# A two-block transformer kernel on one core: the top-k selection moved into the loop over head pairs, and PSUM banks taken in turn

## The chip, the cores and the metric

The kernel runs on one core of a Trainium2 chip. The metric is the device time of one execution in microseconds (us), lower being better. Engines work side by side and meet at semaphores: TensorE (PE) does matrix products and transposes into PSUM, VectorE (DVE), ScalarE (ACT) and GpSimd (POOL) do the rest, SyncE (SP) only issues transfers from DRAM. Each engine runs its own instructions in the order in which they are written. PSUM has 8 banks of 128 x 512 float32 values.

## The reference, cut to what matters

Two blocks of two layers each work on x of 256 tokens x 1024. The change is in the mixer of the first block's two layers (l = 0, 1), and its bank assignment also touches the one softmax attention of the second block (layer 3). The mixer has 8 latent-attention heads ("MLA") and 8 heads that see only selected keys ("DSA"):

```python
proj = h @ w_in
qa, kva, kr, dq, dk, dv, iq, ik, iw = jnp.split(proj, SPLIT_POINTS, axis=-1)
out_a = mla_group(qa, kva, kr, ...)          # heads 0 to 7, all earlier keys
out_b = dsa_group(dq, dk, dv, iq, ik, iw, slopes, n_keep)   # heads 8 to 15
mix = concatenate([out_a, out_b]) @ w_o
x = layer_norm(ALPHA * x + mix)
x = layer_norm(ALPHA * x + grouped_moe(x))   # 16 experts, top 2
```

In `dsa_group` an indexer of 8 small heads gives each query a score for each key, and the 64 keys with the highest scores (`n_keep = 256 // 4`) are kept: softmax heads 8 to 15 see those alone. The latent heads need qa and kva divided by their RMS, an up projection to q, k and v, and a rotation of 32 of the 96 columns of q and k.

## The kernel before, in words

`plan()` lists, before anything is built, every use of a weight slot (`load`) and of a PSUM bank (`job`), in program order. A ring (`Ring.take`) gives each job the next bank, unless a bank is named (`bank=`), which does not move the ring on. The engines' programs look up the bank of a job by its name: `reuse` makes TensorE wait until all earlier users of the bank are drained, `done` and `produced` pass a filled bank on, `drained` and `evacuated` a freed one.

The mixer of a layer runs like this. TensorE computes the projections "ikdk", "iq", "dviw", "a", then eight indexer heads, then "b", "c", the sums of squares "ms", and "d", "e" (the queries of DSA). ScalarE takes each out of PSUM, with relu for the indexer heads. VectorE adds the indexer heads into `work` (L1132), and then makes the selection: 8 rounds (`TOPK // 8`) in which `max` finds the 8 highest values of each row (L1138) and `match_replace` overwrites them in `work` (L1142), for the two query tiles of 128 x 128 and 128 x 256. Two more operations (L1144, L1145) make of it `msel`, the mask that DSA heads add to their scores. Only then does VectorE take the reciprocal of `rstd` and multiply the latents (L1148 to L1150), rotate kr and q, and copy krT into all heads of kT (L1184). TensorE goes on with the q projection once the latents are there (`latents`), transposes krT (L1659), computes kn0 to kn3 and v0, v1, and transposes q (qT0 to qT3, L1677). ScalarE copies qT0 and qT2, VectorE qT1 and qT3 (L1188).

Then comes the loop over head pairs (`heads` on TensorE, `softmax_heads` on ScalarE, `normalise` on GpSimd, a loop in `mixer` on VectorE). Pairs 0 to 3 are MLA, pairs 4 to 7 DSA. A pair p goes through: S(2p), S(2p+1), the scores (TensorE, L1684 for MLA, L1687 for DSA, L2033 in layer 3); scaled, masked and with the row maximum into `prob` (VectorE, L1103, `msel` for DSA); exponentials with row sums (ScalarE, L795); reciprocals of the sums (VectorE, L1112); normalising (GpSimd, L685); the transposes T(2p), T(2p+1) (TensorE, L1582); their copies to `probT` (VectorE, L1120); O(p), the product with the values (TensorE, L1574); its copy to `mixT` (ScalarE, L756). TensorE's turn p has S of pair p, O of pair p-3 and T of pair p-2; ScalarE's turn p has the exponentials of pair p and the copy of O(p-4); VectorE's turn p has the scores of pair p, the reciprocals of pair p-1 and the T copies of pair p-2. `prob` holds 6 heads, so the scores of head k wait for T(k-6).

In this loop the banks are named: S in banks 0 to 3, T in 4 and 5, O in 6 and 7. After it `project_out` multiplies by `w_o` (L1541, y00 to y11), a layer norm follows, and the experts, whose weights stream through 12 slots and one extra; most loads of the first expert pair wait for y11, which frees the slots of `w_o`. Layer 3 uses the same `plan_heads`, `heads`, `softmax_heads` and `normalise` for its 16 heads, with its own VectorE loop and no selection.

Of the kernel before, what the change touches and what calls it, by code (L numbers as in the profile page):

```python
# [26 lines left out]
T = 256  # L27
NT = T // P
# [5 lines left out]
NEG = -1.0e30  # L34
PICKED = -3.0e38
# [134 lines left out]
def plan():  # L170
# [17 lines left out]
    for l in range(DEPTH):  # L188
# [5 lines left out]
        for n in ["ikdk", "iq", "dviw", "rep", "a"] + [f"idx{h}" for h in range(IDX_HEADS)] + ["b", "c", "ms", "d", "e",  # L194
                  "q00", "q01", "q10", "q11", "krT", "kn0", "kn1", "kn2", "kn3", "v0", "v1", "qT0", "qT1", "qT2", "qT3"]:
            job(l, n)
# [101 lines left out]
def plan_heads(job, l, heads):  # L298

    for p in range(heads // 2 + 3):  # L300
        if p < heads // 2:
            for k in (2 * p, 2 * p + 1):
                job(l, f"S{k}", bank=k % 4)
        if p >= 3:
            job(l, f"O{p - 3}", bank=6 + p % 2)
        if 0 <= p - 2 < heads // 2:
            for k in (2 * p - 4, 2 * p - 3):
                job(l, f"T{k}", bank=4 + k % 2)

# [10 lines left out]
def build(nc, io, out):  # L320
    W, J, freed, order = plan()
    with ExitStack() as ctx:
# [172 lines left out]
        def drained(ins, name):  # L495
            ins.then_inc(bank_free[J[name].place], 1)
# [247 lines left out]
        def _(act):  # L744
# [41 lines left out]

            def softmax_heads(l, heads, probs, probsT, outT, sink=False):
                for p in range(heads // 2 + 4):
                    for k in (2 * p, 2 * p + 1) if p < heads // 2 else ():
                        evacuated(act, (l, f"S{k}"))  # L790
                        if sink:
                            nc.scalar.activation(sinkexp[:, k, :], negmax[:, k, :], ACT.Exp, bias=sinks[:, 0, k:k + 1])
                        for t in range(NT):
                            w = probs[:, k % 6, K0[t]:K0[t] + KEYS[t]]
                            last = nc.scalar.activation(w, w, ACT.Exp, bias=negmax[:, k, t:t + 1], scale=-1.0, accum_out=rowsum[:, k, t:t + 1])  # L795
                        if k % 2:
                            last.then_inc(sem("exp_done"), 1)
                    if 0 <= p - 4:
                        b = produced(act, (l, f"O{p - 4}"))
                        drained(copy(outT[:, p - 4, :], b[:, 0:T]), (l, f"O{p - 4}"))  # L800

            def mixer(l):
# [50 lines left out]
                for t in range(NT):  # L853
                    b = produced(act, (l, f"v{t}"))
                    drained(copy(A["v_tok"][:, t, :], b[:, :]), (l, f"v{t}"))
                for j in (0, 2):
                    b = produced(act, (l, f"qT{j}"))
                    drained(copy(A["qT"][0:QK, 2 * j:2 * j + 2, :], b[0:QK, :].rearrange("p (c n) -> p c n", c=2)), (l, f"qT{j}"))
                softmax_heads(l, 2 * HEADS, A["prob"], A["probT"], A["mixT"])

# [207 lines left out]
        def _(dve):  # L1068
# [53 lines left out]
            def mixer(l):  # L1122
# [12 lines left out]

                for _ in range(TOPK // 8):
                    for t in range(NT):
                        last = V.max(A["top8"][:, t, :], work[:, K0[t]:K0[t] + KEYS[t]])  # L1138
                    link(last)
                    for t in range(NT):  # L1140
                        c = slice(K0[t], K0[t] + KEYS[t])
                        last = V.match_replace(work[:, c], A["top8"][:, t, :], work[:, c], PICKED)  # L1142
                    link(last)
                link(V.tensor_scalar(work, work, PICKED / 2, 1.0, ALU.is_lt, ALU.subtract))  # L1144
                link(V.scalar_tensor_tensor(A["msel"], work, -NEG, negdist, ALU.mult, ALU.add))  # L1145

                evacuated(dve, (l, "ms"))
# [37 lines left out]
                pr = A["prob"]  # L1185
                for j in (1, 3):
                    b = produced(dve, (l, f"qT{j}"))
                    drained(V.tensor_copy(A["qT"][0:QK, 2 * j:2 * j + 2, :], b[0:QK, :].rearrange("p (c n) -> p c n", c=2)), (l, f"qT{j}"))  # L1188
                for p in range(HEADS + 2):
# [5 lines left out]
                    if 1 <= p <= HEADS:  # L1195
                        reciprocals(l, p - 1)
                    if p >= 2:
                        copy_probs(l, p - 2, A["probT"])

            def route(l):  # L1200
# [334 lines left out]
        def _(pe):  # L1535
# [57 lines left out]
            def mixer(l):  # L1593
# [58 lines left out]
                for t in range(NT):  # L1652
                    for h in range(2):
                        b = reuse(pe, (l, f"q{t}{h}"))
                        done(product(b[:, 0:384], lambda c: A["qaT"][:, c, tok(t)], lambda c: slot(us[h], 3, 384)[:, c, :], 3), (l, f"q{t}{h}"))
                b = reuse(pe, (l, "krT"))
                pe.wait_ge(sem("kr_roped"), l + 1)
                for t in range(NT):
                    last = nc.tensor.transpose(b[0:QK, tok(t)], A["kr_tok"][:, t, :], ident[:, :])  # L1659
                done(last, (l, "krT"))  # L1660
                uk = slot(loaded(pe, (l, "uk")), 2, 512)
# [7 lines left out]
                for t in range(NT):  # L1669
                    b = reuse(pe, (l, f"v{t}"))  # L1670
                    done(product(b[:, :], lambda c: A["kvaT"][:, c, tok(t)], lambda c: uv[:, c, :], 2), (l, f"v{t}"))
                pe.wait_ge(sem("q_roped"), l + 1)
                for j in range(4):
# [391 lines left out]
```

## Time and profile before

| what | before |
|---|---|
| median of 3 runs | 1525.27 us (1521.59 to 1526.5) |
| profiled execution, device time | 1521.59 us |
| its span, first to last instruction | 1519.8 us |
| mean granted TensorE clock | 0.957 |
| TensorE busy | 1359.2 us, 89% |
| VectorE busy | 704.3 us, 46% |
| ScalarE busy | 506.0 us, 33% |
| GpSimd busy | 120.7 us, 8% |
| loop over head pairs to out projection, layer 0 | 98.86 to 127.29 us |
| the same, layer 1 | 500.89 to 529.25 us |
| the same, layer 3 | 1253.66 to 1284.75 us |

Times in rows are microseconds from the start of the span, unless marked ns. An idle time in brackets stands before the instruction of its row, with the engine, tile and line that ended it. Names of tiles have their buffer numbers left out; `arena` holds most of the mixer's tiles, `bank` is PSUM. The granted clock is a share of TensorE's full speed.

### The profile page before, as it was taken

The page shows a single profiled execution, that of the slowest core. Times are in us where ns is not written, and L with a number is a line of the kernel's source. Part 1 is how long each engine was busy: PE and PEld are TensorE (multiplying, and loading weights), DVE is VectorE, ACT ScalarE, POOL GpSimd, SP SyncE. Part 2 cuts the span into 40 slices and gives each one's busy share as a digit, 9 for nine tenths or more (in the row PEclk, how much of TensorE's full clock was granted, in tenths as well). Part 3 has the DMA queues.
Part 4 walks back from the last instruction along what each step waited for, and adds up shares of the span by engine and source line. Part 5 has one row for each costly group of instructions (what it writes and reads, how often), then busy time and mean ns, then how long its engine had stood idle before and what let it go on. Part 6 is the DMA issues. An engine that isn't in the chain of part 4 may idle for free.

```text
span 1519.8 us, 19678 instructions
## 1 busy us (share of the span) xinstructions
PE 1359.2 (89%) x7728; PEld 958.8 (63%) x7728; DVE 704.3 (46%) x1339; ACT 506.0 (33%) x929; POOL 120.7 (8%) x135
## 2 busy tenths in 40 slices
PE   6998699998699887999886989789999797899997
PEld 3864544443367545443334988469998694599985
DVE  0643411111416542121116489478776716387766
ACT  1352211111122521111113422326755426166553
POOL 1011000000000300000002045030000003000000
PEclk9999799999899998999997999899999899999999
DMA  9430399999935125999998524945675430455650
GB/s 322 180 139 28 149 423 421 421 421 421 373 121 222 56 105 239 422 421 421 422 421 282 178 77 121 180 142 168 198 256 190 159 139 1 138 163 168 229 186 28
DMA packets 128049, 347.72 MB, mean 229 GB/s; under 512 B 8208, under 2 KB 84262, under 8 KB 103396
## 3 DMA queue, kind: packets, MB, share of 16 engines
q1 hardware_dynamic: 122576, 330.19, 57.7%
q0 software_dynamic: 4528, 15.84, 4.4%
q8 instruction: 53, 0.87, 0.2%
q10 hardware_dynamic: 868, 0.63, 0.2%
q14 instruction: 24, 0.20, 0.0%
HBM read 342.44 MB, written 4.19 MB: 228 GB/s over the span
## 4 chain that ended last, share of the span: by engine, by line
PE 74%; DMA 14%; DVE 7%; ACT 3%; issue 2%; POOL 0%; SPq 0%; DVEq 0%; ACTq 0%
PE bank L1541 17%; DMA slot<-in_w_up 13%; PE bank L1732 9%; PE bank L1872 7%; PE bank L1873 7%; PE bank L1874 7%; PE bank L1742 4%; PE bank L1993 2%; PE bank L1995 2%; PE bank L1997 2%; PE bank L1907 2%; PE bank L1753 2%; ACT arena L795 1%; DVE res L1089 1%; DVE x_tok L1092 1%
## 5 line engine op out<-in xcount | busy, mean ns | idle before, releaser
L1872 PE MATMUL bank<-x_high,w_high 128*128 128x256 f32 x912 | 262.8, 288 | 2.3 <-DVE x_low L1339 2.3
L1873 PE MATMUL bank<-x_low,w_high 128*128 128x256 f32 x912 | 261.9, 287 | 0.0
L1874 PE MATMUL bank<-x_high,w_low 128*128 128x256 f32 x912 | 261.7, 287 | 0.0
L1732 PE MATMUL bank<-slot,arena 128*64 128x512 f32 x1024 | 227.5, 594 | 29.3 <-DMA slot<-in_w_up 16.4
L756 ACT ACTIVATE w_high<-slot 128x1024 fp32r<-128x1024 f32 x174 | 174.3, 1051 | 179.3 <-PE bank L1874 96.7
L1732 PEld LDWEIGHTS bank<-slot,arena 128*64 128x64 f32 x1024 | 77.9, 137 | 175.4 <-issue 175.4
L1872 PEld LDWEIGHTS bank<-x_high,w_high 128*128 128x128 f32 x912 | 179.2, 196 | 4.4 <-issue 4.3
L1873 PEld LDWEIGHTS bank<-x_low,w_high 128*128 128x128 f32 x912 | 179.2, 197 | 0.0
L1874 PEld LDWEIGHTS bank<-x_high,w_low 128*128 128x128 f32 x912 | 179.0, 196 | 0.0
L756 ACT ACTIVATE arena<-bank 128x512 f32<-128x512 f32 (+6 forms) x136 | 69.5, 519 | 251.9 <-PE bank L1789 95.5
L1541 PE MATMUL bank<-slot,arena 128*128 128x512 f32 (+1 forms) x320 | 137.6, 590 | 4.6 <-ACT arena L756 3.5
L1437 DVE TENSOR_TENSOR w_low<-slot,w_high 128x1024 fp32r<-128x1024 f32 x88 | 103.8, 1221 | 59.5 <-ACT w_high L756 59.1
L1275 DVE TENSOR_TENSOR arena<-arena,bank 128x512 f32<-128x512 f32 x16 | 11.0, 688 | 237.8 <-PE bank L1732 237.8
L1742 PE MATMUL bank<-slot,arena 128*64 128x512 f32 x512 | 113.4, 595 | 0.5
L1541 PEld LDWEIGHTS bank<-slot,arena 128*128 128x128 f32 x320 | 61.7, 194 | 76.7 <-issue 70.8
L1283 DVE SCALAR_TENSOR_TENSOR y_low<-bank,slot_gates,y_high 128x512 fp32r<-128x512 f32 x32 | 24.0, 751 | 138.3 <-ACT y_high L885 137.5
L1541 PE MATMUL bank<-xT,slot 128*128 128x256 f32 x384 | 84.8, 381 | 0.0
L1541 PEld LDWEIGHTS bank<-xT,slot 128*128 128x128 f32 x384 | 72.5, 190 | 11.8 <-issue 2.1
L1742 PEld LDWEIGHTS bank<-slot,arena 128*64 128x64 f32 x512 | 35.4, 137 | 65.0 <-issue 63.8
L1446 DVE TENSOR_TENSOR w_low<-slot,w_high 128x1024 fp32r<-128x1024 f32 x44 | 51.9, 1221 | 43.0 <-ACT w_high L756 43.0
L871 ACT ACTIVATE arena<-bank 128x512 f32<-128x512 f32 x16 | 9.6, 597 | 174.0 <-PE bank L1732 174.0
L1553 PE MATMUL bank<-ident,x_tok 128*128 128x128 f32 x128 | 25.6, 366 | 46.6 <-DVE x_tok L1092 40.4
(274 smaller groups left out, 1935.8 us busy)
## 6 DMA issues: line engine op xcount, KB each, us to landing
slot<-in_w_gate SPq DMA_DIRECT2D x64, 1024.0 KB, 19.3
slot<-in_w_up SPq DMA_DIRECT2D x64, 1024.0 KB, 20.9
slot<-in_w_down SPq DMA_DIRECT2D x64, 1024.0 KB, 21.3
slot<-in_ffn_w_in SPq DMA_DIRECT2D x44, 1024.0 KB, 7.5
slot<-in_ffn_w_out SPq DMA_DIRECT2D x22, 1024.0 KB, 5.0
slot<-in_hgrn_w_in SPq DMA_DIRECT2D x16, 1024.0 KB, 6.5
slot<-in_w_in SPq DMA_DIRECT2D x10, 1024.0 KB, 11.3
slot<-in_w_o SPq DMA_DIRECT2D x8, 1024.0 KB, 7.0
```

The source lines that it names most:

```text
L756: return nc.scalar.activation(dst, src, ACT.Copy)
L1437: V.tensor_tensor(w_low[c][:, ab, :, :], raw[:, :, P * c:P * (c + 1)], w_high[c][:, ab, :, :].bitcast(F32), ALU.subtract)\
L1446: V.tensor_tensor(flat(w_low[i % 2])[:, half], raw[:, half], flat(w_high[i % 2])[:, half].bitcast(F32), ALU.subtract).then_inc(sem("split" ...
L1541: last = mm(dst, lhs(c), rhs(c), start=(c == 0), stop=(c == n - 1))
L1732: last = mm(banks_gu["gu".index(m)][rows, :], xe[:, 4 * half + c, rows], ws[e][:, c, :], start=(half == 0 and c == 0), stop=(half == 1 and ...
L1742: last = mm(out[rows, :], B["actT"][:, c, rows], slot(W[(l, f"w{e}{c // 2}{names}")], 2, 1024)[:, c % 2, 512 * h:512 * (h + 1)], start=(c ...
L1753: last = mm(b[:, T * i:T * (i + 1)], x[:, t, tok(2 * n + i)], onehot[:, t, 4 * CAP * j:4 * CAP * (j + 1)], start=(k == 0), stop=(k == len( ...
L1872: mm(dst, high[:, k, :], x_high[:, k, :], start=(k == 0), stop=False)
L1873: mm(dst, high[:, k, :], x_low[:, k, :], start=False, stop=False)
L1874: last = mm(dst, low[:, k, :], x_high[:, k, :], start=False, stop=(k == KD - 1))
L1907: last = mm(b[:, tok(h)], k[:, 4 * s + h, tok(t)], q[:, 4 * s + h, tok(t)], start=True, stop=True)
L1993: mm(bs[t][h][:, :], gh[:, k, tok(t)], high[:, k, 512 * h:512 * (h + 1)], start=first, stop=False)
```

## The change

It has four parts. The selection's eight rounds become a function `pick_eight`, called twice in each of VectorE's turns 0 to 3, behind the scores and reciprocals, and the two operations that make `msel` stand at the end of turn 3. The transposes of krT move behind v0 and v1 on TensorE and in the plan. The copies of qT1 and qT3, and in the loop those of T0 to T7, move from VectorE to ScalarE, where they stand behind the copy of O(p-4) in each turn. And the loop's jobs no longer name their banks, so that S, O and T take the ring's banks in program order, in layers 0, 1 and 3.

```diff
@@ plan
-                  "q00", "q01", "q10", "q11", "krT", "kn0", "kn1", "kn2", "kn3", "v0", "v1", "qT0", "qT1", "qT2", "qT3"]:
+                  "q00", "q01", "q10", "q11", "kn0", "kn1", "kn2", "kn3", "v0", "v1", "krT", "qT0", "qT1", "qT2", "qT3"]:
@@ plan_heads
         if p < heads // 2:
-            for k in (2 * p, 2 * p + 1):
-                job(l, f"S{k}", bank=k % 4)
+            job(l, f"S{2 * p}")
+            job(l, f"S{2 * p + 1}")
         if p >= 3:
-            job(l, f"O{p - 3}", bank=6 + p % 2)
+            job(l, f"O{p - 3}")
         if 0 <= p - 2 < heads // 2:
-            for k in (2 * p - 4, 2 * p - 3):
-                job(l, f"T{k}", bank=4 + k % 2)
+            job(l, f"T{2 * p - 4}")
+            job(l, f"T{2 * p - 3}")
@@ scalar: softmax_heads
-            def softmax_heads(l, heads, probs, probsT, outT, sink=False):
+            def softmax_heads(l, heads, probs, probsT, outT, sink=False, copied_here=0):
...
                         drained(copy(outT[:, p - 4, :], b[:, 0:T]), (l, f"O{p - 4}"))
+                    for k in (2 * p - 4, 2 * p - 3):
+                        if 0 <= k < copied_here:
+                            b = produced(act, (l, f"T{k}"))
+                            if k >= 4:
+                                produced(act, (l, f"O{k // 2 - 2}"))
+                            drained(copy(probsT[:, k % 4, :], b[:, 0:NK]), (l, f"T{k}"))
@@ scalar: mixer
-                for j in (0, 2):
+                for j in range(4):
...
-                softmax_heads(l, 2 * HEADS, A["prob"], A["probT"], A["mixT"])
+                softmax_heads(l, 2 * HEADS, A["prob"], A["probT"], A["mixT"], copied_here=HEADS)
@@ vector: mixer
-                for _ in range(TOPK // 8):
-                    for t in range(NT):
-                        last = V.max(A["top8"][:, t, :], work[:, K0[t]:K0[t] + KEYS[t]])
-                    link(last)
-                    for t in range(NT):
-                        c = slice(K0[t], K0[t] + KEYS[t])
-                        last = V.match_replace(work[:, c], A["top8"][:, t, :], work[:, c], PICKED)
-                    link(last)
-                link(V.tensor_scalar(work, work, PICKED / 2, 1.0, ALU.is_lt, ALU.subtract))
-                link(V.scalar_tensor_tensor(A["msel"], work, -NEG, negdist, ALU.mult, ALU.add))
-
...
-                for j in (1, 3):
-                    b = produced(dve, (l, f"qT{j}"))
-                    drained(V.tensor_copy(A["qT"][0:QK, 2 * j:2 * j + 2, :], b[0:QK, :].rearrange("p (c n) -> p c n", c=2)), (l, f"qT{j}"))
+                def pick_eight():
+
+                    for t in range(NT):
+                        last = V.max(A["top8"][:, t, :], work[:, K0[t]:K0[t] + KEYS[t]])
+                    link(last)
+                    for t in range(NT):
+                        c = slice(K0[t], K0[t] + KEYS[t])
+                        last = V.match_replace(work[:, c], A["top8"][:, t, :], work[:, c], PICKED)
+                    link(last)
+
                 for p in range(HEADS + 2):
...
                     if 1 <= p <= HEADS:
                         reciprocals(l, p - 1)
-                    if p >= 2:
+                    if HEADS // 2 <= p - 2:
                         copy_probs(l, p - 2, A["probT"])
+                    if p < HEADS // 2:
+                        pick_eight()
+                        pick_eight()
+                    if p == HEADS // 2 - 1:
+                        link(V.tensor_scalar(work, work, PICKED / 2, 1.0, ALU.is_lt, ALU.subtract))
+                        link(V.scalar_tensor_tensor(A["msel"], work, -NEG, negdist, ALU.mult, ALU.add))
@@ tensor: mixer
-                b = reuse(pe, (l, "krT"))
-                pe.wait_ge(sem("kr_roped"), l + 1)
-                for t in range(NT):
-                    last = nc.tensor.transpose(b[0:QK, tok(t)], A["kr_tok"][:, t, :], ident[:, :])
-                done(last, (l, "krT"))
                 uk = slot(loaded(pe, (l, "uk")), 2, 512)
...
                     done(product(b[:, :], lambda c: A["kvaT"][:, c, tok(t)], lambda c: uv[:, c, :], 2), (l, f"v{t}"))
+                b = reuse(pe, (l, "krT"))
+                pe.wait_ge(sem("kr_roped"), l + 1)
+                for t in range(NT):
+                    last = nc.tensor.transpose(b[0:QK, tok(t)], A["kr_tok"][:, t, :], ident[:, :])
+                done(last, (l, "krT"))
                 pe.wait_ge(sem("q_roped"), l + 1)
```

## Rows read from the trace of the kernel before

**Rows 1.** The page: the chain that ended last, shares by engine.
```profile
PE 74%; DMA 14%; DVE 7%; ACT 3%; issue 2%; POOL 0%; SPq 0%; DVEq 0%; ACTq 0%
```

**Rows 2.** Windows: busy us (instructions) of each engine, then clock, transfer share, GB/s.
```profile
50.00:80.00 30.00, 29.07 (x131) 24.56 (x130) 22.71 (x73) 9.37 (x20) 0.00 (x0) 1.00 0.49 189
100.00:127.00 27.00, 21.21 (x202) 15.89 (x201) 18.54 (x88) 17.68 (x73) 12.84 (x16) 1.00 0.01 3
```

**Rows 3.** VectorE's timeline, layer 0, selection and latents: start us, us, instruction.
```profile
55.51 0.62 DVE L1138 MAX8 arena<-arena 128x8 f32<-128x128 f32 x2
...
67.01 0.36 DVE L1144 TENSOR_SCALAR arena<-arena 128x384 f32<-128x384 f32 x1
...
68.00 3.35 DVE L1148 RECIPROCAL arena<-arena 128x512 f32<-128x512 f32 x1
...
72.27 0.68 DVE L1150 TENSOR_TENSOR arena<-arena 128x512 f32<-128x512 f32 x1
```

**Rows 4.** TensorE's timeline, layer 0: q projection, first scores.
```profile
77.23 7.90 PE L1541 MATMUL bank<-slot,arena 128*128 128x384 f32 x24
...
98.86 4.17 PE L1684 MATMUL bank<-arena 96*128 96x128 f32 x24 [1.08 <-DVE arena L1188]
```

**Rows 5.** VectorE, layer 0, into and in the loop; last, copies of T grouped.
```profile
88.71 2.29 DVE L1184 COPY arena<-bank 32x2048 f32<-32x2048 f32 x1
...
97.82 0.69 DVE L1188 COPY arena<-bank 96x512 f32<-96x512 f32 x1 [0.19 <-PE bank L1677]
100.02 0.29 DVE L1103 CUSTOM_DVE_ANT_0 arena<-bank,tables 128x128 f32<-128x128 f32 x1 [1.51 <-PE bank L1684]
...
109.19 0.29 DVE L1103 CUSTOM_DVE_ANT_0 arena<-bank,arena 128x128 f32<-128x128 f32 x1 [0.15 <-PE bank L1687]
...
110.31 0.17 DVE L1112 RECIPROCAL rinv<-rowsum 128x4 f32<-128x4 f32 x1
...
117.18 0.29 DVE L1103 CUSTOM_DVE_ANT_0 arena<-bank,arena 128x128 f32<-128x128 f32 x1 [0.15 <-PE bank L1687]
...
L1120 DVE COPY arena<-bank 128x384 f32<-128x384 f32 x16 | 8.2, 552 | 5.0 <-PE bank L1582 4.8
```

**Rows 6.** ScalarE's timeline, layer 0: copies of v1 and qT0.
```profile
96.07 1.08 ACT L756 ACTIVATE arena<-bank 128x512 f32<-128x512 f32 x2 [1.12 <-PE bank L1541]
```

**Rows 7.** TensorE's timeline: the loop in layer 0, and both out projections.
```profile
108.24 0.93 PE L1687 MATMUL bank<-arena 64*128 64x128 f32 x8
...
112.05 0.88 PE L1574 MATMUL bank<-arena 128*64 128x128 f32 x12 [0.33 <-ACT arena L756]
112.86 0.87 PE L1582 MATMUL bank<-ident,arena 128*128 128x128 f32 x6
...
125.16 0.88 PE L1574 MATMUL bank<-arena 128*64 128x128 f32 x12 [0.88 <-DVE arena L1120]
127.29 27.70 PE L1541 MATMUL bank<-slot,arena 128*128 128x512 f32 x64 [1.25 <-ACT arena L756]
...
529.25 29.40 PE L1541 MATMUL bank<-slot,arena 128*128 128x512 f32 x64 [1.18 <-ACT arena L756]
```

**Rows 8.** GB/s of the page's 40 slices (38 us each), and one window.
```profile
GB/s 322 180 139 28 149 423 421 421 421 421 373 121 222 56 105 239 422 421 421 422 421 282 178 77 121 180 142 168 198 256 190 159 139 1 138 163 168 229 186 28
...
380.00:390.00 10.00, 7.37 (x36) 2.59 (x34) 0.00 (x0) 0.60 (x1) 0.00 (x0) 1.00 1.02 424
```

**Rows 9.** Layer 3: TensorE, the clock's window, VectorE's scores.
```profile
1259.88 1.54 PE L1582 MATMUL bank<-ident,arena 128*128 128x128 f32 x6 [2.67 <-POOL arena L685]
...
1260.00:1262.00 2.00, 2.00 (x12) 1.67 (x14) 1.32 (x4) 1.98 (x10) 1.61 (x2) 0.50 0.00 0
...
1268.99 0.88 PE L1574 MATMUL bank<-arena 128*64 128x128 f32 x12 [0.64 <-ACT arena L756]
...
1265.64 0.35 DVE L1103 CUSTOM_DVE_ANT_0 arena<-bank,arena,sinks 128x128 f32<-128x128 f32 x1
...
1274.31 0.35 DVE L1103 CUSTOM_DVE_ANT_0 arena<-bank,arena,sinks 128x128 f32<-128x128 f32 x1
```

## The prediction

> **What bounds the kernel now.** I read the page first, then the windows, then the timelines of VectorE, TensorE and ScalarE around the selection and around the loop over head pairs. The page says that the chain that ended last is mostly TensorE's, then transfers, with VectorE holding a small share [rows 1]. So the question is where VectorE's selection (8 rounds of two maxima and two replacements in each layer) lies beside TensorE work, and where it doesn't.
>
> From 50 to 80 us TensorE is busy 29.07 of 30 us [rows 2]. The selection runs there: the first maximum starts at 55.51 and the line behind the eighth round at 67.01, so a round is (67.01 - 55.51) / 8 = 1.44 us. The two closing operations reach to 68.00. The products with rstd, which TensorE needs next, end at 72.27 + 0.68 = 72.95 [rows 3]. TensorE needs them for the q projection, which it starts at 77.23 with no idle time before it [rows 4]. So the selection is hidden in the kernel before, with 77.23 - 72.95 = 4.3 us to spare. Nothing is won by having the latents earlier: what ends last there is TensorE's own work.
>
> The loop over head pairs is different: of the 27 us from 100 to 127, TensorE is busy 21.21, VectorE 18.54, ScalarE 17.68 [rows 2]. There a chain goes around through VectorE, ScalarE, GpSimd and TensorE, and no engine has much slack.
>
> **The selection in the loop.** Scores of pair 0 start at 100.02 on VectorE and those of pair 4 at 109.19 [rows 5]: four pairs take 9.2 us. After the change VectorE, which runs in order, does for the same four pairs the scores and reciprocals, 110.31 + 0.17 - 109.19 = 1.29 us each [rows 5], 4 x 1.29 = 5.2; eight rounds, 8 x 1.44 = 11.5; the closing operations, 68.00 - 67.01 = 1.0 [rows 3]. That is 17.7 us. None of the T copies is left in it: 16 of them took 8.2 us [rows 5], and the half that belongs to T0 to T7, 4.1 us, goes to ScalarE. Pair 4 needs `msel`, and so can't pass the selection. Its scores start 17.7 - 9.2 = 8.5 us later.
>
> **The start of the loop.** The transposes of krT move behind v. They will end just ahead of 96, where ScalarE takes up v1 [rows 6]; VectorE's copy of them took 2.29 us [rows 5], so it ends near 98.2. All four qT copies are now ScalarE's. It did v1 and qT0 from 96.07 to 97.15, 0.54 us each [rows 6]; three more end near 98.8, where before the last ended at 97.82 + 0.69 = 98.51 [rows 5]. The scores on TensorE, at 98.86 before and released by that copy [rows 4], start 0.3 us later. If the krT copy were the last instead, it would be no more than that.
>
> **The banks.** Without fixed banks the loop takes them in turn, and a bank's last user is the one eight places back. In the order S, S, O, T, T the bank of S(2p) was that of O(p-5), from pair 5 on. ScalarE copies O(p-5) only in its turn p-1, behind the exponentials of pair p-1. Before, S(2p) had only to wait for S(2p-4). This closes a new circle, priced by pair 4: scores start at 109.19 [rows 5]; the O copy behind that pair's exponentials lets TensorE go on at 112.05; and from the first S matmul at 108.24 to VectorE's start at 109.19 are 0.95 us [rows 7]. That is 2.86 + 0.95 = 3.8 us a pair, where three pairs took 117.18 - 109.19 = 8.0 us, 2.66 each [rows 5]. Pairs 5, 6 and 7: 3 x (3.8 - 2.66) = 3.4 us. The other new predecessors (T by S, O by T) are done earlier in the engines' own order; I price them at nothing, and at 1 us a layer if that cover is gone.
>
> **The tail.** From the scores of pair 7 at 117.18 [rows 5] to the last O at 125.16 [rows 7] are 8.0 us. Part of it is a backlog, as the last pairs come 2.66 us apart or less and each goes through GpSimd for 12.84 / 8 = 1.6 us [rows 2] and then through all the others. With pairs 3.8 us apart that is thinner; I take 0.4 off, between nothing and 1. ScalarE's 8 more copies, about 0.5 us each by the half of 1.02 that VectorE needs for two, lie in its idle time of 27 - 17.68 = 9.3 us [rows 2].
>
> A layer then pays 8.5 + 0.3 + 3.4 - 0.4 = 11.8 us, two layers 23.6. It passes on in full: most of the next experts' weights are queued behind y11, and the transfers then run at 421 to 423 GB/s from 190 us to 380 us (the sixth slice of 38 us and the four after it [rows 8]). They can't begin sooner, so they don't swallow a delay.
>
> **The last attention, layer 3,** has no selection, but its banks change too. Scores of pairs 4 and 7 start at 1265.64 and 1274.31, 2.89 us a pair; ScalarE's O copy behind pair 4's exponentials lets TensorE go on at 1268.99, 3.35 after those scores' start [rows 9]. With 0.95 as above the circle is 4.3 us: 3 x (4.3 - 2.89) = 4.2, less 0.5 in the tail, 3.7 us.
>
> **The clock.** Where TensorE stood idle for 2.67 us in layer 3, its granted clock fell to 0.50, which is 1.2 of 2.4 GHz, and six T transposes took 1.54 us there [rows 9], against 0.87 at 112.86 in the same loop; in layer 1 the out projection took 29.40 us, against 27.70 in layer 0 [rows 7]. In the changed loop TensorE's 21.2 us of work are spread over nearly 40, with a hole of more than 4 us while VectorE does the rounds of pairs 0 and 1. A fall there is hidden behind VectorE. I add 1.7 us once, for layer 0's projection; the bounds are nothing and rival (b).
>
> Sum: 23.6 + 3.7 + 1.7 = 29.0 us. The profiled execution took 1521.59 (span 1519.8), so the same execution would take 1550.6. The median of before is 1525.27, 3.7 above that execution; with 29 on the median I predict 1554.
>
> **Rivals.** (a) The banks cost nothing, and the late pairs run as close as before. For it: the 0.33 us that TensorE waited for an O copy at 112.05 [rows 7] is all the wait such copies cost there. Against it: ScalarE's order, exponentials first. A layer then pays 8.5 + 0.3 - 0.4 = 8.4, and about 1 for T6 and T7, which come late for pair 6: 9.4; layer 3 pays nothing. 2 x 9.4 + 1.7 = 20.5, so 1546.
> (b) The clock falls in the late pairs as well and stays down into the projections. By the row at 0.50 a T pair takes 0.7 more; I take the same for S and O: 0.7 on each of three circles, three times in the tail, and 1.7 in the projection, 5.9 a layer. Twice that, less the 1.7 counted already, and 3 in layer 3: 29 + 11.8 - 1.7 + 3 = 42, so 1567. For it: TensorE's busy share falls to 21.2 / 40 = 53%. Against it: in the late pairs it is still 2.6 us of 3.8 (68%), and from 380 to 390 us, busy 7.37 of 10, TensorE kept 1.00 [rows 8]. The Trainium skill ("TensorE: Matmul & The Clock Gate", "What's actually happening") says that the array's clock is gated to half by how busy it has lately been; the fall at 1260 us agrees with that rule, and a thinner loop is then a cost of this change.
> (c) Not slower: the loop absorbs the rounds. VectorE has 27 - 18.54 = 8.5 us idle in the loop [rows 2], and 12.5 us of selection less 4.1 of copies are 8.4 us. If every idle microsecond were filled the price would be 0 and the time 1525. It decides if the idle time lies ahead of pair 4's scores. But there, of 9.2 us, scores with reciprocals take 5.2 and two pairs of T copies 2.0, so about 2 us are idle.
> (d) Half way: scores or copies of later pairs are so much quicker behind the selection that half the 23.6 us come back, 1542 less what layer 3 doesn't pay, about 1539.
>
> **How the numbers follow.** The forecast has 0.68 (its own range 1547 to 1561: 1 us a layer for the banks, up to 1 for the tail, the clock from 0 to twice my term), (a) 0.12, (b) 0.12, (c) 0.04, (d) 0.04. 1540 to 1566 leaves out (c), (d), the upper half of (b) and a little of the forecast's edges, less than 2 in 10. A measurement tells this kernel from no change from about 0.3%, 4.6 us. Only (c) lies within that or below: faster 0.02, same 0.02, slower 0.96.
>
> **What would show it.** The rounds stand between the scores of pairs 0 to 3, with 4.2 us from pair to pair; pair 4 starts near 118; the pairs after it are 3.8 us apart, each S released by ScalarE's O copy; layer 0's out projection starts near 139 instead of 127.29; layer 3's pairs 5 to 7 are 4.3 us apart; TensorE wins nothing from 60 to 100 us. I am wrong if pair 4 starts much before 118, if S isn't released by that copy, or if the expert stage moves by less than the end of the loop.

## The result, and the profile after

The changed kernel takes 1552.68 us (median of 4, 1551.14 to 1554.76) against 1524.7 us, the median of four executions of the kernel before; the ratio is 1.0187, with a 95% interval of 1.0172 to 1.0203. It is slower by 28 us; 1554 was forecast, within 1540 to 1566. The profiled execution has a span of 1551.8 us, 32.0 above the 1519.8 of before, at a mean granted clock of 0.942 against 0.957. The two differences are 4 us apart because the profiled execution of before was the fastest of its four (1521.59 against the median of 1524.7), while that of the changed kernel lies 0.9 us above its median (1553.6).

The page first, the chain that ended last:

```profile
PE 72%; DMA 14%; DVE 9%; ACT 3%; issue 2%; SPq 0%; DVEq 0%; POOL 0%; ACTq 0%
```

VectorE has gained 2 points of it [rows 1]. The window of the indexer and the latents (busy us of PE, PEld, DVE, ACT, POOL, then clock, transfer share, GB/s):

```profile
50.00:80.00 30.00, 29.07 (x131) 24.49 (x130) 10.80 (x23) 9.38 (x20) 0.00 (x0) 1.00 0.50 190
102.00:106.00 4.00, 1.30 (x8) 0.85 (x7) 3.86 (x22) 1.88 (x9) 0.35 (x1) 1.00 0.00 0
106.00:110.00 4.00, 2.68 (x12) 2.60 (x13) 3.86 (x22) 1.81 (x9) 1.56 (x3) 0.59 0.00 0
```

From 50 to 80 us TensorE is busy 29.07 of 30 us as before [rows 2], though VectorE fell from 22.71 to 10.80: the selection's place there was free. The other two lines are from the beginning of the loop over head pairs: TensorE is busy 1.30 of 4 us, and then the granted clock falls, to 0.59 on the mean of the next 4 us.

VectorE's timeline in layer 0 (start, duration): the krT copy, the first score tile of each of the 8 pairs, and the rounds of turn 0 between them.

```profile
96.06 2.29 DVE L1179 COPY arena<-bank 32x2048 f32<-32x2048 f32 x1 [7.46 <-PE bank L1678]
100.29 0.29 DVE L1109 CUSTOM_DVE_ANT_0 arena<-bank,tables 128x128 f32<-128x128 f32 x1 [1.94 <-PE bank L1692]
...
101.41 0.61 DVE L1184 MAX8 arena<-arena 128x8 f32<-128x128 f32 x2
...
102.84 0.62 DVE L1184 MAX8 arena<-arena 128x8 f32<-128x128 f32 x2
...
104.28 0.29 DVE L1109 CUSTOM_DVE_ANT_0 arena<-bank,tables 128x128 f32<-128x128 f32 x1
...
108.33 0.29 DVE L1109 CUSTOM_DVE_ANT_0 arena<-bank,tables 128x128 f32<-128x128 f32 x1
...
112.38 0.29 DVE L1109 CUSTOM_DVE_ANT_0 arena<-bank,tables 128x128 f32<-128x128 f32 x1
...
116.43 0.36 DVE L1205 TENSOR_SCALAR arena<-arena 128x384 f32<-128x384 f32 x1
...
117.42 0.29 DVE L1109 CUSTOM_DVE_ANT_0 arena<-bank,arena 128x128 f32<-128x128 f32 x1
...
121.92 0.29 DVE L1109 CUSTOM_DVE_ANT_0 arena<-bank,arena 128x128 f32<-128x128 f32 x1 [3.21 <-PE bank L1695]
...
125.74 0.29 DVE L1109 CUSTOM_DVE_ANT_0 arena<-bank,arena 128x128 f32<-128x128 f32 x1 [2.53 <-PE bank L1695]
...
129.56 0.29 DVE L1109 CUSTOM_DVE_ANT_0 arena<-bank,arena 128x128 f32<-128x128 f32 x1 [1.51 <-PE bank L1695]
```

Pair 4 starts 117.42 - 100.29 = 17.1 us behind pair 0, where it was 9.2 [rows 5]. Turns of 4.05 us hold the scores, the reciprocals and two rounds, with nothing idle in brackets. Behind pair 4 the pairs are 4.50, 3.82 and 3.82 us apart, and before each VectorE waits for an S product. TensorE shows what that product waited for:

```profile
77.15 7.90 PE L1549 MATMUL bank<-slot,arena 128*128 128x384 f32 x24
...
99.14 4.17 PE L1692 MATMUL bank<-arena 96*128 96x128 f32 x24 [1.43 <-ACT arena L756]
107.32 1.54 PE L1590 MATMUL bank<-ident,arena 128*128 128x128 f32 x6 [4.01 <-POOL arena L685]
...
120.28 1.62 PE L1695 MATMUL bank<-arena 64*128 64x128 f32 x8 [2.01 <-ACT arena L756]
...
124.78 0.93 PE L1695 MATMUL bank<-arena 64*128 64x128 f32 x8 [0.40 <-ACT arena L756]
...
128.60 0.93 PE L1695 MATMUL bank<-arena 64*128 64x128 f32 x8 [1.28 <-ACT arena L756]
...
137.54 0.88 PE L1582 MATMUL bank<-arena 128*64 128x128 f32 x12 [0.88 <-DVE arena L1126]
139.51 27.70 PE L1549 MATMUL bank<-slot,arena 128*128 128x512 f32 x64 [1.10 <-ACT arena L756]
```

The q projection starts at 77.15 without idle time, as before [rows 4]. S of pairs 5, 6 and 7 (L1695, at 120.28, 124.78, 128.60) are each released by ScalarE's L756. That line makes the O copies and now the T copies too. For pair 7 only one copy stands there, that of O(2), behind the last exponential of pair 6, and S starts 0.41 us after the copy's start:

```profile
127.70 0.49 ACT L795 ACTIVATE arena<-arena,negmax 128x256 f32<-128x256 f32 x1
...
128.19 0.36 ACT L756 ACTIVATE arena<-bank 128x256 f32<-128x256 f32 x1
```

The out projection starts at 139.51 instead of 127.29, and takes 27.70 us [rows 7].

Layer 1 has the same picture, with the out projection at 556.29 and 27.70 us long, where it had run partly at the lower clock for 29.40 [rows 7]:

```profile
556.29 27.70 PE L1549 MATMUL bank<-slot,arena 128*128 128x512 f32 x64 [1.10 <-ACT arena L756]
```

In layer 3, VectorE's first score tiles of pairs 4 to 7:

```profile
1292.52 0.35 DVE L1109 CUSTOM_DVE_ANT_0 arena<-bank,arena,sinks 128x128 f32<-128x128 f32 x1 [0.16 <-PE bank L2041]
...
1296.83 0.35 DVE L1109 CUSTOM_DVE_ANT_0 arena<-bank,arena,sinks 128x128 f32<-128x128 f32 x1 [1.66 <-PE bank L2041]
...
1301.14 0.35 DVE L1109 CUSTOM_DVE_ANT_0 arena<-bank,arena,sinks 128x128 f32<-128x128 f32 x1 [1.66 <-PE bank L2041]
...
1306.17 0.35 DVE L1109 CUSTOM_DVE_ANT_0 arena<-bank,arena,sinks 128x128 f32<-128x128 f32 x1 [1.79 <-PE bank L2041]
```

These are 4.31, 4.31 and 5.03 us apart, 2.89 before [rows 9].

The 32.0 us of the spans go by place like this, each as the difference of the two chains at the same instruction: layer 0 up to its out projection 12.2; from there to layer 1's sums of squares 1.6 (the clock at the start of the experts); layer 1 up to its out projection 13.2; the projection itself -1.7; experts and layer 2 up to layer 3's first scores 0.7; layer 3's loop 5.9; the rest 0.1.

### The profile page after: what moved, and what is told of

Same layout as the page of the kernel before. It is cut to its first block, busy times and chain, and to the rows that moved or that the text cites. A ratio compares the mean times of both kernels' runs of the same rounds, so it can differ in the third digit from the quotient of the medians.

```text
span 1551.8 us, 19682 instructions
## 1 busy us (share of the span) xinstructions
PE 1376.5 (89%) x7728; PEld 972.1 (63%) x7728; DVE 693.0 (45%) x1319; ACT 514.5 (33%) x949; POOL 120.8 (8%) x135
## 4 chain that ended last, share of the span: by engine, by line
PE 72%; DMA 14%; DVE 9%; ACT 3%; issue 2%; SPq 0%; DVEq 0%; POOL 0%; ACTq 0%
PE bank L1549 17%; DMA slot<-in_w_up 13%; PE bank L1740 9%; PE bank L1880 7%; PE bank L1881 7%; PE bank L1882 7%; PE bank L1750 4%; PE bank L2001 2%; PE bank L2003 2%; PE bank L2005 2%; PE bank L1915 2%; PE bank L1761 2%; ACT arena L795 1%; DVE res L1095 1%; DVE x_tok L1098 1%
## 5 line engine op out<-in xcount | busy, mean ns | idle before, releaser
L756 ACT ACTIVATE w_high<-slot 128x1024 fp32r<-128x1024 f32 x174 | 174.3, 1051 | 178.8 <-PE bank L1882 94.5
L756 ACT ACTIVATE arena<-bank 128x512 f32<-128x512 f32 (+6 forms) x156 | 77.9, 517 | 253.6 <-PE bank L1797 95.5
L1549 PEld LDWEIGHTS bank<-xT,slot 128*128 128x128 f32 x384 | 72.5, 190 | 11.8 <-issue 2.1
## 6 DMA issues: line engine op xcount, KB each, us to landing
slot<-in_w_up SPq DMA_DIRECT2D x64, 1024.0 KB, 20.8
```

Source lines behind the costliest of these rows:

```text
L756: return nc.scalar.activation(dst, src, ACT.Copy)
L1549: last = mm(dst, lhs(c), rhs(c), start=(c == 0), stop=(c == n - 1))
```

## The experiments

All times are medians, before being 1524.0 to 1524.5 us in these sets. "Span" is the one profiled execution of each kernel.

**The two parts apart.** First the changed kernel with named banks:

```diff
         if p < heads // 2:
-            job(l, f"S{2 * p}")
-            job(l, f"S{2 * p + 1}")
+            for k in (2 * p, 2 * p + 1):
+                job(l, f"S{k}", bank=k % 4)
         if p >= 3:
-            job(l, f"O{p - 3}")
+            job(l, f"O{p - 3}", bank=6 + p % 2)
         if 0 <= p - 2 < heads // 2:
-            job(l, f"T{2 * p - 4}")
-            job(l, f"T{2 * p - 3}")
+            for k in (2 * p - 4, 2 * p - 3):
+                job(l, f"T{k}", bank=4 + k % 2)
```

> The changed kernel with the loop's banks named again (S 0 to 3, T 4 and 5, O 6 and 7). My theory (selection and bank circle are two separate costs): layer 3 goes back to its 31.1 us from the first scores to the out projection; in layers 0 and 1 pair 4 still starts 8.2 us late, but pairs 5 to 7 lose their 3.8 us circle and the loop takes 38 instead of 40.4 us. In all 10 to 12 us less than the changed kernel: 1541 to 1543, that is 16 to 19 above before. Rival (the banks cost nothing, the selection is all of it): 1552, layer 3 unchanged at 37 us.

Measured: 1546.63 (1541.79 to 1549.07), ratio 1.0149 (1.0124 to 1.0174), span 1540.0. VectorE's first score tiles of pairs 4 to 7:

```profile
117.33 0.29 DVE L1109 CUSTOM_DVE_ANT_0 arena<-bank,arena 128x128 f32<-128x128 f32 x1
...
118.73 0.29 DVE L1109 CUSTOM_DVE_ANT_0 arena<-bank,arena 128x128 f32<-128x128 f32 x1
...
123.59 0.29 DVE L1109 CUSTOM_DVE_ANT_0 arena<-bank,arena 128x128 f32<-128x128 f32 x1 [3.52 <-PE bank L1695]
...
126.36 0.29 DVE L1109 CUSTOM_DVE_ANT_0 arena<-bank,arena 128x128 f32<-128x128 f32 x1 [0.15 <-PE bank L1695]
```

Pair 4 is as late as in the changed kernel, 17.1 us behind pair 0. The three steps behind it sum to 9.0 us instead of 12.1, and the out projection starts at 136.32, 3.2 us earlier. Layer 3's gaps went back to those of before. The median lies above my range: by medians this kernel is 6.1 us faster than the changed one, by the profiled spans 11.8, where 10 to 12 were expected. The repeat below bears on this.

Then the kernel before with its banks in turn, the same edit backwards:

```diff
         if p < heads // 2:
-            for k in (2 * p, 2 * p + 1):
-                job(l, f"S{k}", bank=k % 4)
+            job(l, f"S{2 * p}")
+            job(l, f"S{2 * p + 1}")
...
```

> The kernel before with only the banks taken in turn, selection and copies where they were. My theory: pairs 5 to 7 go from 2.66 to 3.8 us apart in layers 0 and 1 (3.4 us a layer) and from 2.9 to 4.3 us in layer 3 (with the clock 5.9 us, as in the changed kernel): 12 to 13 us above before, 1537. The two parts then add up to the change, or to a little more, as the late pairs can't pay for both twice. Rival (the banks cost nothing where the loop isn't thinned by the selection): 1525.

Measured: 1538.7 (1538.03 to 1541.15), ratio 1.0096 (1.0071 to 1.0122), span 1536.5. TensorE's S products of pairs 5 to 7 in layer 0:

```profile
113.07 0.93 PE L1687 MATMUL bank<-arena 64*128 64x128 f32 x8 [1.19 <-ACT arena L756]
...
116.89 0.93 PE L1687 MATMUL bank<-arena 64*128 64x128 f32 x8 [1.29 <-ACT arena L756]
...
120.71 0.93 PE L1687 MATMUL bank<-arena 64*128 64x128 f32 x8 [1.28 <-ACT arena L756]
```

They are 3.82 us apart, each released by ScalarE, with no selection in the loop. In layer 3 the gaps are 4.31, 4.31 and 5.04 us, those of the changed kernel. So the banks alone cost 14.2 us, and rival (a) is out.

**Which wait it is.** The changed kernel, banks in turn, with the O copy first in ScalarE's turn:

```diff
                 for p in range(heads // 2 + 4):
+                    if 0 <= p - 4:
+                        b = produced(act, (l, f"O{p - 4}"))
+                        drained(copy(outT[:, p - 4, :], b[:, 0:T]), (l, f"O{p - 4}"))
                     for k in (2 * p, 2 * p + 1) if p < heads // 2 else ():
...
-                    if 0 <= p - 4:
-                        b = produced(act, (l, f"O{p - 4}"))
-                        drained(copy(outT[:, p - 4, :], b[:, 0:T]), (l, f"O{p - 4}"))
```

> The changed kernel, banks in turn, but ScalarE's copy of O(p-4) ahead of the exponentials in each turn. My theory says that S of pair p waits for exactly this copy, so the circle of 3.8 us opens and the loop runs nearly as with named banks: 1541 to 1545. Rival (another of the new bank predecessors, S behind a T copy or T behind scores, or simply fewer free banks): the circle stays at 3.8 us and the time at 1552.

Measured: 1542.66 (1541.99 to 1543.89), ratio 1.012 (1.0096 to 1.0144), span 1540.2. S of pairs 5, 6 and 7 on TensorE:

```profile
118.59 0.93 PE L1695 MATMUL bank<-arena 64*128 64x128 f32 x8
...
123.00 0.93 PE L1695 MATMUL bank<-arena 64*128 64x128 f32 x8
...
125.77 0.93 PE L1695 MATMUL bank<-arena 64*128 64x128 f32 x8
```

None of them waits for anything in brackets now, with the same banks, and the kernel is 10 us faster than the changed one (the next run takes about 1.6 of these off). The circle was the order of two things in ScalarE's turn, and not the number of banks.

The same move in the kernel before:

> The kernel before with the same move of the O copies. With named banks O(p) only waits for O(p-2), which was copied long before, apart from 0.33 us in three turns a layer. Expected within 1.5 us of before, 1523 to 1526. If it is slower by more, moving the O copy has a price of its own (ScalarE waiting for O with the exponentials behind it), which would have to be taken off the third run's result.

Measured: 1522.88 (1521.62 to 1523.6, 10 executions), ratio 0.9985 (0.9974 to 0.9996). The gaps of pairs 4 to 7 in layer 0 are 2.56 us each, where one was 2.87: the 0.33 us waits for an O copy [rows 7] are gone. It is 0.15% below before, the only kernel here whose interval lies under 1. So about 1.6 us of the 10 us above are a gain that the move also brings with named banks.

**The other parts alone.** The kernel before with krT behind v, and the copies of qT1, qT3 and T0 to T7 on ScalarE:

```diff
-                for j in (0, 2):
+                for j in range(4):
...
-                softmax_heads(l, 2 * HEADS, A["prob"], A["probT"], A["mixT"])
+                softmax_heads(l, 2 * HEADS, A["prob"], A["probT"], A["mixT"], copied_here=HEADS)
...
-                    if p >= 2:
+                    if HEADS // 2 <= p - 2:
                         copy_probs(l, p - 2, A["probT"])
```

> The kernel before with the other two parts of the change alone: krT behind v, and the copies of qT1, qT3 and T0 to T7 on ScalarE; selection ahead of the latents, named banks. My prediction priced the start at 0.3 us a layer and the T copies at nothing. Expected within 2 us of before (1523 to 1527): the pairs are paced by TensorE's 2.56 us of S, O and T, which the copies don't touch. Rival (ScalarE, with exponentials of 1.8 us and copies of 1.2 us a pair, becomes the slowest engine for pairs 2 to 5): pairs 3 us apart there, up to 2 us a layer, 1529.

Measured: 1525.13 (1524.52 to 1527.67), ratio 1.0009 (1.0 to 1.0019). By the profile the loop is 1.4 us longer in each of layers 0 and 1 (100.40 to 129.07, against 100.02 to 127.29). Pairs 3 to 7 are 3.22, 2.78, 3.49 and 2.78 us apart instead of 2.89, 2.56, 2.87 and 2.56, and each O product waits for ScalarE there, by 0.25 to 0.95 us. In this execution layer 1's projection ran at the full clock, 27.70 us, which took 1.7 us of it back. The mechanism of the rival is there: 1.4 us a layer, where it allowed up to 2, though the median lies 4 us under its 1529.

The kernel before with the selection behind the latents and the rotation of kr:

```diff
-                for _ in range(TOPK // 8):
...
-                link(V.scalar_tensor_tensor(A["msel"], work, -NEG, negdist, ALU.mult, ALU.add))
-
                 evacuated(dve, (l, "ms"))
...
                 dve.wait_ge(sem("kr_roped"), l + 1)
+                for _ in range(TOPK // 8):
...
+                link(V.scalar_tensor_tensor(A["msel"], work, -NEG, negdist, ALU.mult, ALU.add))
```

> The kernel before with the whole selection moved behind the latents and the rotation of kr, where VectorE stands idle 12 to 15 us up to the rotation of q. The latents come 3.5 us earlier. The prediction says that this wins nothing, since TensorE is busy without a break up to the q projection: the same as before, 1523 to 1526, with the q projection starting at the same time. Rival (the latents' lead counts): up to 3 us a layer less, 1518. If the selection ends behind 85.7 us, the rotation of q is late by the difference and the loop with it, up to 1 us a layer.

Measured: 1524.29 (1521.24 to 1527.51), ratio 1.0008 (0.9995 to 1.0021), no difference. VectorE's timeline: reciprocal of rstd, first maximum, the last operation of the selection, rotation of q.

```profile
64.32 3.35 DVE L1137 RECIPROCAL arena<-arena 128x512 f32<-128x512 f32 x1 [9.07 <-ACT arena L840]
...
70.04 0.62 DVE L1154 MAX8 arena<-arena 128x8 f32<-128x128 f32 x2
...
81.93 0.56 DVE L1161 SCALAR_TENSOR_TENSOR arena<-arena,tables 128x384 f32<-128x384 f32 x1
85.56 0.29 DVE L1172 TENSOR_TENSOR arena<-arena,rope_cs 128x128 f32<-128x128 f32 x1 [3.07 <-ACT arena L756]
```

The latents are ready at 69.3 instead of 72.95 us [rows 3], and TensorE's q projection starts at 77.00 with no idle time all the same. Neither the early latents nor the selection's place ahead of the loop matters; the whole selection fits where VectorE is idle.

**The rounds.** The changed kernel with one round a turn; four of eight rounds are left out, so that only 32 keys are marked:

```diff
                     if p < HEADS // 2:
-                        pick_eight()
                         pick_eight()
```

> The changed kernel with one round in each of VectorE's turns 0 to 3 instead of two; the other four rounds are left out, so only the 32 highest keys are marked. My theory (VectorE's order makes each round cost its full 1.44 us): pair 4 starts 4 x 1.44 = 5.8 us earlier in each layer, turns 2.6 us apart, less where S6 then waits for T0: 9 to 11.5 us less than the changed kernel, 1541 to 1544. Rival (c) of the prediction, that idle time absorbs part of the rounds: the first four rounds would be nearly free, then the second four pay all, and it comes to 12 us or more less, 1540 or below.

Measured: 1547.32 (1545.43 to 1549.87), ratio 1.016 (1.0143 to 1.0178), span 1543.5. VectorE's first score tiles of pairs 0 to 4:

```profile
100.44 0.29 DVE L1109 CUSTOM_DVE_ANT_0 arena<-bank,tables 128x128 f32<-128x128 f32 x1 [1.97 <-PE bank L1691]
...
102.99 0.29 DVE L1109 CUSTOM_DVE_ANT_0 arena<-bank,tables 128x128 f32<-128x128 f32 x1
...
105.60 0.29 DVE L1109 CUSTOM_DVE_ANT_0 arena<-bank,tables 128x128 f32<-128x128 f32 x1
...
109.26 0.29 DVE L1109 CUSTOM_DVE_ANT_0 arena<-bank,tables 128x128 f32<-128x128 f32 x1 [1.08 <-issue]
...
113.18 0.29 DVE L1109 CUSTOM_DVE_ANT_0 arena<-bank,arena 128x128 f32<-128x128 f32 x1
```

Turns 0 and 1 are each 1.44 us shorter than with two rounds, turn 2 only 0.4, turn 3 1.1. Ahead of pair 3 VectorE stands still for 1.08 us. The profile names no releaser, but TensorE is then at S of pair 3, behind T0 and T1, at the lower clock:

```profile
106.02 1.39 PE L1589 MATMUL bank<-ident,arena 128*128 128x128 f32 x6 [2.57 <-POOL arena L685]
107.21 2.67 PE L1691 MATMUL bank<-arena 96*128 96x128 f32 x8
```

By spans the four rounds left out were worth 8.3 us instead of 11.5, by medians 5.4. The median lies above my range of 1541 to 1544. The second kernel here, with no round in the loop, serves as a floor, with the reserve that its T copies are still VectorE's. From the first scores to the out projection, layers 0 and 1 take 30.8 and 30.6 us there, 34.3 and 34.2 with one round a turn, 39.2 and 39.6 with two. So the first four rounds together with the two closing operations, 6.7 us of VectorE's work a layer, cost 3.6 us, and the next four, 5.75 us of work, cost 4.9 to 5.4. About half of the first rounds is absorbed: they are cheaper than the next four, as (c) has it, but far from free. By medians it is the other way round, 8.6 and 5.4 us; part of that is layer 3, which has no round and took 1.0 us longer here (36.9 against 35.9), at the lower clock in its last O and T products. By these rows, what bounds the loop with short turns is how soon TensorE gets to S of pair 3.

**The selection alone.** The kernel before with only the rounds in turns 0 to 3; banks named, all copies where they were:

```diff
-                for _ in range(TOPK // 8):
...
+                def pick_eight():
...
                     if p >= 2:
                         copy_probs(l, p - 2, A["probT"])
+                    if p < HEADS // 2:
+                        pick_eight()
+                        pick_eight()
+                    if p == HEADS // 2 - 1:
...
```

> The kernel before with only the selection moved into VectorE's turns 0 to 3; banks named, all copies where they were. VectorE then has the copies of T0 to T3 between the rounds as well, so pair 4 starts 2 x 1.0 us later than in the changed kernel, near 119.4 in layer 0, and the late pairs pay for T4 to T7 on VectorE. If moving the copies to ScalarE offsets part of the selection's price, this is slower than the named-bank kernel of the first set: 1546 to 1550 by the profiled execution, 5 to 8 us above that one's 1541.8. Rival (the copies' move is worth nothing, as in the kernel before, where it cost 1.4 us a layer): the same as that kernel or less.

Measured: 1546.76 (1546.52 to 1548.52), ratio 1.0153 (1.0134 to 1.0171), span 1544.7. Pair 4 starts 19.0 us behind pair 0 (100.62 to 119.60), 1.9 us more than with the copies on ScalarE, as expected. The loop from pair 0's scores to the out projection takes 39.2 us in layer 0, against 36.1 in the first kernel. By spans that is 4.7 us for both layers, a little under the 5 to 8 expected; by medians 0.1 to 2.2, which is inconclusive.

**Named banks once more**, the same kernel as the first:

> The changed kernel with named banks once more. Its four executions gave 1541.8 and three times 1546.5 to 1549.1, at mean clocks of 0.950 and 0.944 to 0.947. If the clock's chance is the difference, the times again spread over 1541 to 1549 with the clock, and a profile of a slow one shows stretches at 0.50 in the late pairs or the projection, not another order of work. If the first profile was an exception, all of these lie at 1546 to 1549.

Measured: 1544.52 (1544.42 to 1544.66), ratio 1.0134 (1.0116 to 1.0153), span 1542.7. These four agree, so neither the spread over 1541 to 1549 came again, nor 1546 to 1549. The two profiles of one program differ like this; TensorE's O and T at the same place of the loop, first kernel, then the repeat:

```profile
121.03 0.88 PE L1582 MATMUL bank<-arena 128*64 128x128 f32 x12 [2.33 <-ACT arena L756]
121.83 0.87 PE L1590 MATMUL bank<-ident,arena 128*128 128x128 f32 x6
```

```profile
122.40 1.55 PE L1582 MATMUL bank<-arena 128*64 128x128 f32 x12 [2.77 <-ACT arena L756]
123.87 1.54 PE L1590 MATMUL bank<-ident,arena 128*128 128x128 f32 x6
```

Both stand 20.8 us behind pair 0's scores (100.21 and 101.57), but in the repeat the clock is down just here: 1.55 and 1.54 us instead of 0.88 and 0.87. Pair 6 then starts 6.50 us behind pair 5 instead of 4.86, and the out projection 1.3 us later in the loop. In the first profile the lower stretch lay earlier, beside VectorE's rounds, where it cost nothing. Of the 2.7 us between the two spans, 1.4 arise ahead of the loop, where the repeat is late already, and 1.3 here.

**The two harmless moves together**, selection behind the rotation of kr and the O copies first:

> The two changes that cost nothing or won a little, together: selection behind the rotation of kr, O copies ahead of the exponentials. Neither touches what the other does, so 1522 to 1523.5 as with the O copies alone (1522.9, ratio 0.9985), 0.1% below before. If the earlier latents are worth anything with the thinner ScalarE wait, below 1521.5.

Measured: 1523.23 (1522.28 to 1524.31, 12 executions), ratio 0.9992 (0.9983 to 1.0001). It can't be told from the O copies alone, nor surely from before.

The copies-only kernel with the O copies first:

> The fifth kernel together with ScalarE's O copies ahead of the exponentials. The O copies alone gave 1522.9 against 1524.5. If the moved T copies are free, the same 1522 to 1523; if they shorten the stretch from pair 2 to pair 3 (3.62 us, where VectorE copies T0 and T1 between its scores), 1 us a layer less, 1521. If ScalarE is the slowest engine of pairs 2 to 5, it is worse than the O copies alone, 1525 or more.

Measured: 1523.29 (1521.91 to 1526.89), ratio 0.9991 (0.9979 to 1.0004). The first stretches didn't shorten: from pair 2 to pair 3 it is 3.63 us still. The loop is again 0.8 us longer than before (100.40 to 128.50), so the moved T copies take back what the O copies gave.

## Why the prediction was right, and where it was off

- **The selection was hidden, and nothing is won ahead of the loop.** Right: the q projection starts at 77.15 in the changed kernel and at 77.00 with the selection in VectorE's gap.
- **Pair 4's delay.** 8.5 us were forecast, 117.42 - 100.29 - 9.17 = 8.0 measured. Of the 17.1 us the rounds and the two closing operations take 12.5, as forecast; what is left for scores and reciprocals is 1.16 us a pair, where I had read 1.29 off one pair. Back to back with the rounds they overlap at their edges.
- **The start of the loop.** 0.3 us, from 98.86 to 99.14, right in layer 0. In layer 1 the krT copy ends last, at 512.34 + 2.29 = 514.63, and S starts 0.74 us later behind the sums of squares than before. "No more than that" was too narrow.
- **The circle through the banks.** 3.8 us a pair forecast, 3.82 measured in both layers and in the kernel with nothing but the banks changed; 4.3 forecast and 4.31 measured in layer 3. Moving the O copy opened it. These are the best-founded steps.
- **The T copies on ScalarE.** They were priced at nothing, because ScalarE's idle time of 9.3 us had room for them. Alone they weren't free: the loop of the kernel before grew by 1.4 us a layer, since each O product then waited for ScalarE. Beside the selection their move won 3.1 us in layer 0 (39.2 against 36.1 us). The room in idle time decided neither.
- **The tail.** 0.4 us off was wrong, and so was 0.5 in layer 3. From pair 7's scores to the last O it is 137.54 - 129.56 = 7.98 us, exactly as before. GpSimd has two pairs to do in one go at the end, 1.6 us each, before (first line) as after (the other two):

```profile
118.55 3.18 POOL L685 TENSOR_TENSOR arena<-arena,rinv 128x256 f32<-128x256 f32 x4 [0.95 <-DVE rinv L1112]
...
127.11 1.61 POOL L685 TENSOR_TENSOR arena<-arena,rinv 128x256 f32<-128x256 f32 x2 [2.21 <-DVE rinv L1118]
130.92 3.18 POOL L685 TENSOR_TENSOR arena<-arena,rinv 128x256 f32<-128x256 f32 x4 [2.21 <-DVE rinv L1118]
```

The reciprocals of pair 6 stand behind the scores of pair 7 in VectorE's turn, and those of pair 7 follow 1.5 us later, whatever the distance of the pairs. I had taken for a backlog what is the order of the code.
- **The clock.** The term of 1.7 us for layer 0's projection was in the wrong place: that projection took 27.70 us, and layer 1's got 1.7 us shorter. The fall came in the loop instead. TensorE waited 4.01 us for GpSimd up to 107.32, and behind it six T transposes took 1.54 us, as they do at 0.50 of the clock, 1.2 of 2.4 GHz [rows 9]. Beside VectorE's rounds it is hidden, as forecast. It comes through at pair 5 of layers 0 and 1 (4.50 and 4.54 instead of 3.82 us), at pair 7 in layer 3 (5.03 instead of 4.31), and ahead of pair 4 there (3.44 behind pair 3, against 2.60 before). That is rival (b)'s mechanism, about 0.7 us each time, but it doesn't stay down. The 3.44 is not a price of the change: it stands in the kernel before with only the O copies moved too (3.43), with named banks, and the kernel with one round a turn has 2.60 with banks in turn. The Trainium skill ("TensorE: Matmul & The Clock Gate", "What's actually happening") says that the array's clock is gated to half by how busy it has lately been; this fall behind 4.01 us of waiting agrees with it. The 1567 us of (b) did not come, since the clock came back each time.
- **Layer 3.** 3.7 us forecast, 5.9 measured: the circles as forecast, plus 0.7 and 0.8 of clock, of which the 0.8 isn't the change's, and 0.5 for the tail that didn't shorten.
- **The delay passes on in full.** Right: the waits for expert weights in the chain begin 13.5 us later in layer 0 (287.52 against 273.98), after a loop 12.2 us late, and nothing is won back.
- **The sum.** 29.0 us on the profiled execution, 32.0 measured; 29 on the median, 28.0 measured. That the median is as near as this is partly luck: the terms came out as 12.2 and 13.2 where I had 11.8, 5.9 where I had 3.7, and the clock gave back 1.7 us at layer 1's projection, where I had added 1.7 at layer 0's, but took 1.6 at the start of the experts and 0.7 in each of the three loops. Layer 0's 12.2 are 0.3 for the start, 8.0 up to pair 4, 3.5 for the three circles and 0.7 of clock in them, less 0.2 behind the last O.
- **Rival (a)** was priced at 1546 for banks that cost nothing. The kernel with named banks, which is that case, took 1546.63 and 1544.52.
- **Do the parts add up?** In the loops they do. From the first scores to the out projection (to layer 3's own as well), the three loops together are 12.8 us longer with the banks alone, 17.9 with the rest alone (the first profile with named banks) and 30.2 with both. Layer 3's 5.9 us belong to the banks alone. By medians they don't: 14.2 and 20 to 22 us, together 28. The 7 to 8 us between lie outside the loops or in the executions' scatter; which, stays open.

## What to carry to other kernels

Idle time of an engine is only room for more work if it lies where nothing behind it on the same engine is waited for. VectorE had 8.5 us idle in the loop for 8.4 us of new work, and the price was still nearly all of it (8.0 us at pair 4), while the same work was free 30 us earlier beside a busy TensorE.

Taking buffers in turn turns each engine's written order into a dependence: ask of each buffer who had it last and what stands before that release in its engine's turn. Here one copy behind the exponentials cost 1.2 to 1.4 us a pair, and moving it ahead of the exponentials opened the circle with the same buffers.

## What the runs showed of the hardware that was not expected

The changed kernel with named banks took 1541.8 us in one execution and 1549.1 in another on the same chip, with mean granted clocks of 0.950 and 0.944; the kernel before spread over 1521.3 to 1527.8. Two profiles of that one program had the same order of work and the half clock at different places, at 114.62 us beside VectorE's rounds in one, at 122.40 on the path in the other. That this is all of the 7 us wasn't shown, as the slowest execution has no profile. Both spreads are 0.4 to 0.5% of the time, so a difference of that size between single executions of such kernels says nothing on its own.

The granted clock also fell where TensorE had no long wait. In the kernel before, it was 1.00 from 526 to 529 us in layer 1, with TensorE busy for 1.18 of the 3 us, and 0.60 on the mean of 529 to 531, under the out projection; the longest single wait ahead of it there was 1.18 us.
